# One product shape in the attention scores, and turned tokens stored in load order

**Profiler page.** The page is one execution under the profiler, slowest core; times in us unless marked ns, Lnnn a source line. Parts: engine busy times, 40 slices in busy tenths (PEclk is TensorE's granted clock), DMA queues, the critical chain, the costliest instruction groups (busy, mean ns, idle before and its releaser), DMA issues.

```text
span 555.6 us, 9597 instructions; the slowest of 8 cores (550.7 to 555.6 us)
## 1 busy us (share of the span) xinstructions
PE 521.1 (94%) x3541; PEld 467.6 (84%) x3541; DVE 368.9 (66%) x764; ACT 265.2 (48%) x509; POOL 243.0 (44%) x331
## 2 busy tenths in 40 slices
PE   0899999899999999999999998999999999999993
PEld 0889899899898989897888887877888889999872
DVE  2754543686767677498777679696786676737924
ACT  3643232333323222266684855755666565534431
POOL 3530020301102020278666746687576646785440
PEclk9999999999999999999999999999999999999997
DMA  8969966758484943489776366834973573344932
GB/s 209 324 194 254 291 183 154 209 145 234 133 232 116 258 112 109 122 188 292 278 200 184 106 156 179 239 111 131 278 160 124 145 207 105 112 153 152 245 96 76
DMA packets 49215, 99.95 MB, mean 180 GB/s; under 512 B 3984, under 2 KB 28816, under 8 KB 49168
## 3 DMA queue, kind: packets, MB, share of 16 engines
q1 hardware_dynamic: 49168, 99.33, 62.8%
HBM read 81.49 MB, written 17.83 MB: 179 GB/s over the span
## 4 chain that ended last, share of the span: by engine, by line
PE 75%; DVE 9%; DMA 6%; POOL 3%; ACT 3%; issue 2%; SPq 1%; DVEq 0%; ACTq 0%
PE PJ L645 25%; PE PJ L634 16%; PE PJ L621 13%; PE SC L682 4%; PE PJ L661 4%; PE SC L680 3%; PE OB L715 3%; DMA PB<-x_t 2%; DVE PB L1290 2%; DMA PB<-x_rows 2%; PE TB L695 2%; POOL WKV L1045 2%; DMA Wraw<-w_stream 2%; PE SC L763 2%; POOL Wp L1045 1%
## 5 line engine op out<-in xcount | busy, mean ns | idle before, releaser
L1045 POOL TENSOR_TENSOR Wp<-Wraw,Wp 128x256 fp32r<-128x256 f32 x180 | 139.0, 802 | 87.9 <-ACT Wp L837 87.9
L645 PE MATMUL PJ<-hT,Wp 128*128 128x256 f32 (+2 forms) x1032 | 133.8, 287 | 0.6 <-DVE CT L1368 0.5
L645 PEld LDWEIGHTS PJ<-hT,Wp 128*128 128x128 f32 x1032 | 128.7, 190 | 2.9 <-issue 2.4
L621 PE MATMUL PJ<-hT,WKV 128*128 128x256 f32 x768 | 96.0, 287 | 3.1 <-DVE hT L1163 2.6
L621 PEld LDWEIGHTS PJ<-hT,WKV 128*128 128x128 f32 x768 | 95.1, 196 | 3.8 <-issue 3.5
L634 PE MATMUL PJ<-WKV,hT 128*128 128x512 f32 x384 | 89.5, 392 | 0.5 <-DVE GT L1175 0.5
L1045 POOL TENSOR_TENSOR WKV<-Wraw,WKV 128x256 fp32r<-128x256 f32 x92 | 70.4, 794 | 37.9 <-ACT WKV L837 37.9
L634 PEld LDWEIGHTS PJ<-WKV,hT 128*128 128x128 f32 x384 | 71.4, 188 | 15.3 <-DVE GT L1175 0.7
L1052 POOL TENSOR_TENSOR xst<-xst,nhalf 128x1 f32<-128x1 f32 x16 | 9.5, 592 | 138.3 <-DVE xst L1132 138.3
L837 ACT ACTIVATE Wp<-Wraw 128x1024 fp32r<-128x1024 f32 x57 | 60.1, 1055 | 15.0 <-PE PJ L661 6.6
L1243 DVE SCALAR_TENSOR_TENSOR ACCS<-UA,col,ACCS 128x256 f32<-128x256 f32 x116 | 55.7, 533 | 0.1
(11 more groups left out here) (155 smaller groups left out, 729.7 us busy)
## 6 DMA issues: line engine op xcount, KB each, us to landing
Wraw<-w_stream SPq DMA_DIRECT2D x84, 512.0 KB, 5.0
PB<-x_rows SPq DMA_DIRECT2D x16, 512.0 KB, 8.8
PB<-x_t SPq DMA_DIRECT2D x16, 512.0 KB, 11.4
keys<-GT SPq DMA_DIRECT2D x64, 128.0 KB, 3.3
values<-PB SPq DMA_DIRECT2D x16, 512.0 KB, 4.3
WKV<-keys SPq DMA_DIRECT2D x16, 512.0 KB, 8.6
WKV<-values SPq DMA_DIRECT2D x16, 512.0 KB, 7.9
PB<-x_rows SPq DMA_DIRECT2D x1, 1024.0 KB, 6.8
```

The costliest lines, as they stand in the source:

```text
L621: mm = pe.matmul(pj(r)[:, 0:HALF], WKV[:, h, 1 if q == 2 else 0, k * P:(k + 1) * P], hT[:, 1 if q == 1 else 0, k, at:at + HALF], start=(k ...
L645: mm = pe.matmul(pj(r)[:, 0:n], W[:, 1 if q == 2 else 0, k * P:(k + 1) * P], hT[:, 1 if q == 1 else 0, k, first:first + n], start=(k == 0 ...
L1045: a = pool.tensor_tensor(split_slot(w)[:, 1, cols_], raw(w)[:, cols_], split_slot(w)[:, 0, cols_].bitcast(F32), ALU.subtract)
```

**Old kernel.**

- Time, median of 3 runs: 559.67 us (559.1 to 559.84)
- Profiled execution, time and span of its slowest core: 557.38 us, 555.6 us
- TensorE products busy: 521.1 us, 94%
- VectorE, ScalarE, GpSimd busy: 66%, 48%, 44%
- Chain that ended last: TensorE 75%, VectorE 9%, DMA 6%
- Score products L680, L682: 64 of each, from 253 to 466 us
- Loads of turned tokens: 16 of 512 KB, 11.4 us to landing

**Computes.**

```python
h = rmsnorm(x, norm_g)
proj = h @ w_in                       # split into a, q, k, v, b_z, c, gates
qh = q.reshape(b, s, 4, 2, 64); kh = k.reshape(b, s, 4, 2, 64); vh = v.reshape(b, s, 4, 128)
scores = einsum("bqhmd,bkhmd->bhmqk", qh * 64 ** -0.5, kh)      # causal
p = softmax(scores)
a = p[:, :, 0] - lam * p[:, :, 1]
o = rmsnorm(einsum("bhqk,bkhe->bqhe", a, vh), subln_g) * (1 - lam_init)
y_b = (o.reshape(b, s, 512) * silu(b_z)) @ w_b_out
merged = g0 * y_a + g1 * y_b + g2 * y_c
out = rmsnorm(x + merged @ w_o, final_g)
```

**Change tried.** The low parts of the queries are written to both halves of the partitions (four VectorE instructions for each head in place of two), and the second score product contracts over all 128 rows. It so adds the product of low by low parts. On the host, the turned tokens are laid out as each load takes them: a partition's part of a load is 4 KB in one piece, where it was four pieces of 1 KB.

```diff
         def queries_lo(h, m):
-            return hT[0:DK, :, 2 * h + m, BEFORE * HALF:BEFORE * HALF + P]
+            return hT[:, :, 2 * h + m, BEFORE * HALF:BEFORE * HALF + P]
...
                 for i in range(X_LOADS):
-                    ks, n = slice(i * KT // X_LOADS, (i + 1) * KT // X_LOADS), D // X_LOADS
-                    sp.dma_start(x_raw(f)[:, ks, :], x_t[i * n:(i + 1) * n, f * HALF:(f + 1) * HALF]
-                                 .rearrange("(k p) n -> p k n", p=P)).then_inc(xt_loaded[f % 2][i], 16)
+                    ks = slice(i * KT // X_LOADS, (i + 1) * KT // X_LOADS)
+                    sp.dma_start(x_raw(f)[:, ks, :], x_t[f, i, :, :, :]).then_inc(xt_loaded[f % 2][i], 16)
...
-                    mm = pe.matmul(SC[k % 2][:, m, 0:w], queries_lo(h, m)[:, t, :], KM[0:DK, m, keys],
+                    mm = pe.matmul(SC[k % 2][:, m, 0:w], queries_lo(h, m)[:, t, :], KM[:, m, keys],
                                    start=False, stop=True)
...
-                        a = dve.scalar_tensor_tensor(out=queries_lo(h, m), in0=full, scalar=QSCALE, in1=hi,
-                                                     op0=ALU.mult, op1=ALU.subtract)
+                        for half in range(2):
+                            a = dve.scalar_tensor_tensor(out=queries_lo(h, m)[map_rows(half), :, :], in0=full,
+                                                         scalar=QSCALE, in1=hi, op0=ALU.mult, op1=ALU.subtract)
...
+def token_columns(rows):
+
+    return rows.reshape(HALVES, HALF, X_LOADS, KT // X_LOADS, P).transpose(0, 2, 4, 3, 1)
...
-        arrays = {"x_rows": rows, "x_t": rows.T}
+        arrays = {"x_rows": rows, "x_t": token_columns(rows)}
```

**Predicted.** The prediction took TensorE to bound the kernel where the change acts. From 559.7 us it took 13.7 us for the scores, added 1 us for the VectorE writes and took 1 us for the layout: 546.0 us, range 540.5 to 553.0.

**After the run.** Run time went down by 3.1%.

The changed kernel takes 542.71 us, median of 4 runs, against 559.75 us for the kernel before, 17.0 us less. The ratio is 0.9693, 95% interval 0.9667 to 0.9718. The time lies in the forecast range of 540.5 to 553.0 us, and is 3.3 us under the 546.0 us forecast.

What follows compares the result with a forecast made beforehand.

Steps and rivals of the forecast that it cites:

- the forecast's way to the other side: Score-unit gaps come from loading query weights: nothing saved, later query banks cost 1 to 2 us, 561 us; slower: chance 0.04.
- The wider contraction costs no columns: Score products on TensorE: contracting over 128 rows adds no columns, so four products take 4 x 0.228 = 0.91 us.
- The price of a unit: Score unit on TensorE: 1.51 us falls to 0.91 us with one shape, 0.60 us less, 19.2 us for 32 units.
- How much of it reaches the end: Of the 32 score units' saving, 90% for about 17 (9.2 us), half for about 15 (4.5 us): 13.7 us.
- The extra VectorE writes: Eight more VectorE instructions for the queries' low parts, 3.4 us of VectorE, mostly covered by a TensorE group: 1 us charged.
- The layout of the turned tokens: Loads of turned tokens in four-times longer pieces: 1 us gained from the first load, nothing from later ones.

**Why the prediction was right, and which terms were off.**

**The main cause.** The kernel became 17.0 us faster (559.75 to 542.71 us) because the products of a score unit have one shape. Before, products over 128 and over 64 rows alternated. At each change TensorE's next weight load did not run under the product before it: a unit of four products of 512 columns took 1.61 us, and with all products over 128 rows it takes 0.93 us; with 0.10 us more saved at the start of what follows it, a unit saves 0.78 us, 0.19 to 0.20 us for each of its four changes. With the score change alone the kernel was 2.7% faster (ratio 0.9729, 0.9704 to 0.9755); against a kernel with all of it but the 128 rows, the difference is 16.8 us. The proof that the change of shape costs, and not the 64-row product, is the order of the kernel before changed to both 128-row products and then both 64-row ones: a unit then took 1.22 us, and its two 64-row products took 0.66 us, one weight load of 0.18 us and 0.24 us for each product, where each had its own load of 0.18 us on top while they alternated with 128-row ones. The number of weight loads is the same in all these kernels, so the loading of the query weights by itself, the forecast's way to the other side, is not the price. The Trainium skill, in "TensorEngine Tiling (Array Packing)", section "Tiling Modes" (Key Properties), says that a switch of tiling mode drains the engine, and lists 64 rows as a row-tiled mode. The traces here agree: at a change the next weight load begins only after some 0.24 us of idle time, about as long as the product before it takes, and each change costs 0.19 to 0.20 us.

**"The wider contraction costs no columns": right.** Products over 128 rows of 512 columns start 0.23 us apart, the same as value products.

**The price of a unit, forecast 0.60 us: too small.** The forecast read 1.51 us for a unit from the pieces of the chain and took the first gap for one between equal shapes. It isn't: it too lies between a 128-row and a 64-row product, and the first piece of the chain begins where the chain leaves the group before, not where the product starts. From start to start in the timeline a unit took 1.61 us, and saves 0.68 us, 21.8 us for 32 units; with the 0.10 us behind each unit it is 25.0 us, where the forecast had 19.2 us.

**How much of it reaches the end, forecast 13.7 us: the share close, the map wrong.** Measured are 16.8 us for the shape alone, 15.3 us with the extra writes and 1.5 us for these. The forecast let 71% through (13.7 of 19.2 us) and the runs show 67% (16.8 of 25.0 us), but that the shares agree is in part luck. The forecast gave 90% to some 17 units in stretches where the chain was nearly all TensorE and half to some 15 in the middle, from 300 to 400 us, where in fact 13 start. And TensorE, full from 250 to 300 us before, is idle for 4.7 of those 50 us after, so that stretch lost as much as the middle, while from 400 us on nearly nothing was lost. Over the whole attention stretch TensorE's waits grew from 2.9 to 12.7 us, all but 1.3 us of the latter for VectorE, so of 25.0 us saved some 10 us were left there. The stretch between the first and the last score products shrank by 14.5 us, and 1.9 us were lost just ahead of it. Chain shares of before tell who bounds a stretch until the bound engine is made faster; VectorE at 78% busy was near enough to take over. With VectorE relieved of most of the map combination in both kernels, that stretch shrank by 17.0 us in place of 14.5, and the distance between the kernels was 20.1 us (19.3 us by the ratios). The times alone leave this second number open, as their intervals overlap.

**The extra VectorE writes, forecast 1 us: right in kind, too small.** Alone they cost 1.5 us (ratio 1.0026, 1.0010 to 1.0042). Each head's writes take 1.73 us where they took 0.86, and TensorE waits 0.7 us ahead of one group and 1.4 us ahead of another. A group of 3 us did not cover it, because the writes come after the four ScalarE copies and after whatever VectorE has in hand.

**The layout of the turned tokens, forecast 1 us: too small.** Alone it gives 2.8 us (ratio 0.9951, 0.9931 to 0.9971). It takes 6144 packets out of 49215, and the share of the DMA engines in the first part falls (from 0.79 to 0.73 between 32 and 110 us on one core), but the first product starts only about 0.2 us sooner. Part of the 2.8 us may be the clock: the slowest core was granted 0.972 in place of 0.967, and the six cores that were not held lower ran 1.6 us shorter. Where the gain comes in is left open.

Worked out from the separate runs, 15.3 us for the scores (with the cost of the writes in it) and 2.8 us for the layout make 18.1 us, in agreement with the measured 17.0 us within the intervals. The sum of the forecast, 13.7 for the scores less 1 for the writes plus 1 for the layout, was under these 18.1 us by 2.6 us at the scores with their writes and 1.8 us at the layout; both terms were mis-sized on the same side, and the mechanism held.

**What to carry to other kernels.**

Where a short contraction stands among full ones, look at the start-to-start distance in the timeline and at weight loads idle on "issue": if the distance jumps where the row count changes, fill the contraction to 128 rows with something harmless or useful, or, if that costs too much, group products of one shape. Measure a unit from start to start, with what follows it. And before giving a bounding engine's saving to the end, look at the second busiest engine in the same stretch: here one at 78% took back some 10 of 25 us.

**What the hardware showed that was not expected.**

The steps of a unit do not show the price of a change evenly. In the unit of before the first 64-row product starts 0.32 us after the 128-row one (305.11 to 305.43), and the other three steps are 0.42 to 0.44 us. The weight loads account for it: the first product's load ran under the group before the unit, the others stand inside their step (0.24 us idle and 0.18 us of loading make 0.42 us), and the load of what follows the unit stands behind it. Counted to the seventeenth product behind the unit, four changes cost 0.78 us, two 0.39 us and none nothing.

And freeing VectorE made the kernel before 7.1 us faster, some 2 us of it with a higher granted clock. The stretch of the scores alone shrank by 4.3 us, though TensorE waited for VectorE only 2.9 us there: a small visible wait was no upper limit of what the engine cost.
